# Start of an encoder kernel: modulation vectors loaded on the sync queue, tokens on the pool queue, the norm inside the second vector

### Which function is being tuned?

```python
c_act = silu(c)                                       # (1, 1024)
mod = c_act @ mod_w[i] + mod_b[i]                     # mod_w: (2, 1024, 6*1024) float32
sh_a, sc_a, g_a, sh_f, sc_f, g_f = split(mod, 6)      # six "vectors" of each layer
h = rms_norm(x, norm_g[i, 0]) * (1 + sc_a) + sh_a
qkv = h @ w_in[:, ...]                                # first projection, then attention
```

### What was edited?

The tiles of vectors 0 and 1 come on the sync queue into ten places of 512 KB: the halves of weight buffers 3 to 5, and the four `mraw` buffers. The first weight tile is asked for between the two vectors, tiles 1 and 2 behind them, tiles 3 to 5 when the places are free. The tokens come on the pool queue, which fetches vectors from the third on. The vector c is loaded in its transposed form by a DMA of its own. VectorE takes up vector 0 ahead of the copies of the bias and norm columns, and does the norm and the first low part within vector 1. The last two of the four groups of transposed tokens go to banks 2 and 3, and their transposes do not wait for the evacuation of the first two. TensorE runs idle products (on zeros, 512 columns each, into an unused bank) on events of the vectors and of the modulation. ScalarE modulates ahead of the high parts of weight tiles 1 and 2.

```diff
+FIRST = 10
...
             at = ((k // 2) * 4 + (k % 2) * 2 + post) * KC
             return vcol[:, at:at + KC]
+        first_slots = [raw[SPL + i // 2][:, i % 2 * D:i % 2 * D + D] for i in range(2 * SPL)] + [m[:, :] for m in mraw]
+
+        def first_at(m):
+
+            return m if m < FIRST else m - FIRST
+
+        def turned_bank(k, q):
+            return q if k == 0 and q >= 2 else 4 + q % 2
+
         def waits(eng, s, value):
             if not isinstance(value, int) or value > 0:
...
                         fetch(M_QKV + n * 2 + c, rr, columns(w_in, half * 512 + g * 3 * D + n * D + c * 256),
                               (KC, 256))
-            tokens = dram["x"].rearrange("o (a b c) d -> c b (o a) d", b=4, c=4)
-            for c in range(4):
-                for b in range(4):
-                    at = (c % 2 * 4 + b) * 16
-                    sp.dma_start(xs[at:at + 16, c // 2, :], tokens[c, b]).then_inc(setup, 16)
-            qkv_group(0, 0, 0, range(SPL))
-            sp.wait_ge(mod_used, 13)
-            qkv_group(0, 0, 0, range(SPL, 6))
+            def first_vector(V):
+
+                for kc in range(KC):
+                    m = KC * V + kc
+                    waits(sp, mod_used, m - FIRST + 1)
+                    sp.dma_start(first_slots[first_at(m)], dram["mod_w"][0, kc * P:(kc + 1) * P, V * D:(V + 1) * D])\
+                      .then_inc(first_landed[first_at(m)], 16)
+
+            first_vector(0)
+            qkv_group(0, 0, 0, range(1))
+            first_vector(1)
+            qkv_group(0, 0, 0, range(1, SPL))
+            for k in range(SPL, 6):
+                sp.wait_ge(mod_used, FIRST + 2 * (k - SPL) + 2)
+                qkv_group(0, 0, 0, range(k, k + 1))
             sp.dma_start(cst[:, C_DIST:NCONST], dram["consts"][:, C_DIST:NCONST]).then_inc(dist_landed, 16)
             with sp.Fori(1, NG) as g:
                 qkv_group(0, g, g)
...
                     src = dram["mod_w"][layer, kc * P:(kc + 1) * P, bass.ds(v * D, D)]
                     pool.dma_start(mraw[kc % MRAW][:, :], src).then_inc(mod_landed[kc % MRAW], 16)
-            fetch_vector(0, 0)
-            with pool.Fori(1, 6) as v:
+            tokens = dram["x"].rearrange("o (a b c) d -> c b (o a) d", b=4, c=4)
+            for c in range(4):
+                for b in range(4):
+                    at = (c % 2 * 4 + b) * 16
+                    pool.dma_start(xs[at:at + 16, c // 2, :], tokens[c, b]).then_inc(x_landed, 16)
+            with pool.Fori(2, 6) as v:
                 fetch_vector(0, v)
             with pool.Fori(0, 6) as v:
                 fetch_vector(1, v)
...
                     act.wait_ge(xT_done, 4 * k + q + 1)
                     for j in range(2):
                         kc = 2 * q + j
-                        ins = act.activation(ht[:, kc, :], bank(4 + q % 2, j * T, j * T + T), ACT.Identity,
+                        ins = act.activation(ht[:, kc, :], bank(turned_bank(k, q), j * T, j * T + T), ACT.Identity,
                                              bias=shift_of(k)[:, kc:kc + 1], scale=acol[:, k, kc:kc + 1])
                     ins.then_inc(ht_done, 1)
                 if split:
...
                 act.activation(gb[:, :], ps[:, 4 * BANK:6 * BANK], ACT.Copy).then_inc(gb_done, 1)
+            act.dma_start(vcol[:, 64:72], dram["c"].rearrange("b (k p) -> p (b k)", p=P),
+                          allow_slow_non_contiguous=True).then_inc(c_landed, 16)
             act.dma_start(rows[0:64, 0, :], dram["norm_g"].rearrange("l n (k p) -> (l n k) p", p=P)).then_inc(vectors, 16)
-            act.dma_start(rows[64:72, 0, :], dram["c"].rearrange("b (k p) -> (b k) p", p=P)).then_inc(vectors, 16)
             act.dma_start(rows[0:96, 1, :], dram["mod_b"].rearrange("l (k p) -> (l k) p", p=P)).then_inc(vectors, 16)
             act.dma_start(cst[:, 0:C_DIST], dram["consts"][:, 0:C_DIST]).then_inc(vectors, 16)
             for n, name in enumerate(("l1_q_norm_g", "l1_k_norm_g")):
                 act.dma_start(gq[:, n, :], dram[name].rearrange("(a d) -> a d", a=1).broadcast_to([P, DH]))\
                    .then_inc(setup, 16)
             act.dma_start(rw[:, :, :], dram["l1_router_w"].rearrange("(k p) e -> p k e", p=P)).then_inc(setup, 16)
-            act.wait_ge(cols, 1)
+            act.wait_ge(c_landed, 16)
             act.activation(ccol[:, :], vcol[:, 64:72], ACT.Silu).then_inc(c_act, 1)
             act.wait_ge(setup, SETUP)
+            act.wait_ge(x_landed, TOKENS)
             squares(0, [xs[:, tt, :] for tt in range(NT)])
-            for s in range(SPL):
+            high(0)
+            modulated(0)
+            for s in range(1, SPL):
                 high(s)
-            modulated(0)
             def turned_high(q, pairs):
...
                 src_ready()
                 for q in range(4):
                     if q >= 2:
-                        pe.wait_ge(ht_done, 2 * k + q - 1)
+                        if k:
+                            pe.wait_ge(ht_done, 2 * k + q - 1)
                         if after:
                             after(q - 2)
                     for j in range(2):
                         for tt in range(NT):
                             kc = 2 * q + j
-                            ins = pe.transpose(bank(4 + q % 2, (2 * j + tt) * P, (2 * j + tt + 1) * P),
+                            ins = pe.transpose(bank(turned_bank(k, q), (2 * j + tt) * P, (2 * j + tt + 1) * P),
                                                xo[:, tt, kc * P:(kc + 1) * P], ident)
                     ins.then_inc(xT_done, 1)
...
             pe.wait_ge(zeroed, 1)
             pe.wait_ge(vectors, VECTORS)
-            pe.transpose(bank(4, 0, 72), rows[0:72, 0, :], ident[0:72, 0:72])
+            pe.transpose(bank(4, 0, 64), rows[0:64, 0, :], ident[0:64, 0:64])
             pe.transpose(bank(4, 128, 224), rows[0:96, 1, :], ident[0:96, 0:96]).then_inc(turned, 1)
+            idle_products(6, [(mod_used, n) for n in range(4, KC)], 3)
             column_sums(0)
+            transpose_stream(0, lambda: (pe.wait_ge(xn_done, 2), pe.wait_ge(cols, 1)))
+            idle_products(6, [(mod_used, n) for n in range(KC + 3, 2 * KC)], 5)
             column_sums(1)
-            transpose_stream(0, lambda: (pe.wait_ge(xn_done, 2), pe.wait_ge(cols, 1)))
+            idle_products(6, ((colsum, 2), (mcol_done, 2), (acol_done, 1), (ht_done, 1)), 5)
             def out_part(k, m, sub, j, tt):
...
             def mod_tile(V, kc):
-                dve.wait_ge(mod_landed[kc % MRAW], 16 * (2 * V + kc // MRAW + 1))
-                src, c = mraw[kc % MRAW][:, :], ccol[:, kc:kc + 1]
+                c = ccol[:, kc:kc + 1]
+                if isinstance(V, int) and V < 2:
+                    m = KC * V + kc
+                    dve.wait_ge(first_landed[first_at(m)], 16 * (m // FIRST + 1))
+                    src = first_slots[first_at(m)]
+                else:
+                    dve.wait_ge(mod_landed[kc % MRAW], 16 * (2 * (V - 2) + kc // MRAW + 1))
+                    src = mraw[kc % MRAW][:, :]
                 if kc == 0:
                     waits(dve, colsum, V)
                     dve.tensor_scalar(acc[:, :], src, c, None, ALU.mult).then_inc(mod_used, 1)
...
                     dve.wait_ge(xT_done, 4 * k + q + 1)
                     for j in range(2):
                         kc = 2 * q + j
-                        ins = dve.tensor_scalar(ht[:, kc, :], bank(4 + q % 2, j * T, j * T + T),
+                        ins = dve.tensor_scalar(ht[:, kc, :], bank(turned_bank(k, q), j * T, j * T + T),
                                                 acol[:, k, kc:kc + 1], shift_of(k)[:, kc:kc + 1], ALU.mult, ALU.add)
                     ins.then_inc(htv_done, 1)
...
             y_banks = [ps[:, 2 * tt * BANK:2 * (tt + 1) * BANK] for tt in range(NT)]
             dve.memset(zb[:, :], 0.0).then_inc(zeroed, 1)
+            dve.wait_ge(c_act, 1)
+            for kc in range(KC):
+                mod_tile(0, kc)
             dve.wait_ge(turned, 1)
-            dve.tensor_copy(vcol[:, :], bank(4, 0, 72))
+            dve.tensor_copy(vcol[:, 0:64], bank(4, 0, 64))
             dve.tensor_copy(bcol[:, :], bank(4, 128, 224)).then_inc(cols, 1)
             dve.wait_ge(cols, 1)
-            dve.wait_ge(c_act, 1)
-            for V in range(2):
-                for kc in range(KC):
-                    mod_tile(V, kc)
-                if V == 0:
+            mod_store(0)
+            for kc in range(KC):
+                mod_tile(1, kc)
+                if kc == 1:
                     normalise(0, 0)
-                mod_store(V)
+                if kc == 3:
+                    low(0)
+            mod_store(1)
             modulation(0)
-            low(0)
             modulated(0)
             low_stationary(0)
             for s in range(1, SPL):
```

More of the change, by code:

```diff
@@ L15 @@
 DGE_RING = 3072
-VECTORS = 4 * 16
-SETUP = 19 * 16
+VECTORS = 3 * 16
+SETUP = 3 * 16
+TOKENS = 16 * 16
 R_CHOSEN = 13
@@ L286, in build @@
```

(3 more changed lines are left out.)

### What does the profiler show before the change?

One profiled execution on the slowest core, in us unless ns is written; L12 is line 12 of the kernel. 1 busy time (PEld: TensorE's weight loads), 2 busy tenths in 40 slices (PEclk: granted clock), 3 DMA queues, 4 the chain that ended last, 5 costly groups with the idle time before them and its releaser, 6 DMA issues. The chain is left out here.

```text
span 1867.0 us, 25871 instructions
## 1 busy us (share of the span) xinstructions
PE 1716.0 (92%) x9941; PEld 1388.2 (74%) x9941; DVE 1372.9 (74%) x1236; ACT 1087.9 (58%) x1074; POOL 51.4 (3%) x100
## 2 busy tenths in 40 slices
PE   0998998899999998989898999999999999999996
PEld 0997898679999875656676776767677766788784
DVE  4557556667776668559678887987988688898885
ACT  2344443553333345457766677777767678767773
POOL 2000000001111000000000000000000000000000
PEclk9998999899999999988899999999999999999998
DMA  9866177038887622249878998988999899999992
GB/s 298 300 236 227 58 259 261 11 123 284 311 293 260 226 83 88 84 156 360 314 288 312 336 357 296 394 317 319 364 342 365 293 351 359 385 346 340 364 346 90
DMA packets 244300, 503.84 MB, mean 270 GB/s; under 512 B 10296, under 2 KB 82144, under 8 KB 244192
## 3 DMA queue, kind: packets, MB, share of 16 engines
q1 hardware_dynamic: 228688, 451.44, 67.8%
q0 software_dynamic: 13824, 50.34, 7.3%
q10 hardware_dynamic: 1680, 0.60, 0.2%
HBM read 501.29 MB, written 1.05 MB: 269 GB/s over the span
## 5 line engine op out<-in xcount | busy, mean ns | idle before, releaser
L1404 DVE TENSOR_TENSOR wlo<-raw,whi 128x2048 fp32r<-128x2048 f32 x428 | 968.2, 2286 | 319.7 <-ACT whi L546 318.6
L546 ACT ACTIVATE whi<-raw 128x2048 fp32r<-128x2048 f32 x428 | 807.3, 1909 | 221.1 <-PE ps L863 85.5
L1225 PE MATMUL ps<-whi,ahi 128*128 128x512 f32 x896 | 300.5, 412 | 14.7 <-ACT whi L546 8.5
L1229 PE MATMUL ps<-wlo,ahi 128*64 128x512 f32 (+1 forms) x896 | 262.1, 400 | 16.6 <-DVE wlo L1404 16.5
L859 PE MATMUL ps<-ahi,whi 128*128 128x256 f32 x816 | 232.8, 285 | 2.0 <-DVE alo L1459 1.8
L863 PE MATMUL ps<-alo,whi 128*128 128x256 f32 x816 | 232.0, 284 | 0.0
L866 PE MATMUL ps<-ahi,wlo 128*128 128x256 f32 x816 | 231.8, 284 | 0.0
L1225 PEld LDWEIGHTS ps<-whi,ahi 128*128 128x128 f32 x896 | 167.9, 193 | 61.1 <-issue 24.5
L1229 PEld LDWEIGHTS ps<-wlo,ahi 128*64 128x64 f32 (+1 forms) x896 | 138.3, 157 | 91.2 <-DVE wlo L1404 28.3
L859 PEld LDWEIGHTS ps<-ahi,whi 128*128 128x128 f32 x816 | 157.5, 193 | 3.2 <-issue 3.0
L863 PEld LDWEIGHTS ps<-alo,whi 128*128 128x128 f32 x816 | 157.5, 193 | 0.3
(11 more groups left out here) (241 smaller groups left out, 2066.4 us busy)
## 6 DMA issues: line engine op xcount, KB each, us to landing
raw<-l_exp_w_gate SPq DMA_DIRECT2D x112, 1024.0 KB, 7.1
raw<-l_exp_w_up SPq DMA_DIRECT2D x112, 1024.0 KB, 7.9
raw<-l_exp_w_down SPq DMA_DIRECT2D x112, 1024.0 KB, 6.9
mraw<-mod_w POOLq DMA_DIRECT2D x96, 512.0 KB, 5.6
raw<-l_w_in SPq DMA_DIRECT2D x42, 1024.0 KB, 5.2
raw<-l_ffn_w_gate SPq DMA_DIRECT2D x14, 1024.0 KB, 5.5
raw<-l_ffn_w_up SPq DMA_DIRECT2D x14, 1024.0 KB, 6.9
raw<-l_ffn_w_down SPq DMA_DIRECT2D x14, 1024.0 KB, 6.4
```

The source lines that it names most:

```text
L546: act.activation(whi[s % SPL][:, :], raw[s % RAW][:, :], ACT.Copy).then_inc(hi_done, 1)
L1225: ins = pe.matmul(dst, stat, whi[s % SPL][:, a:a + BANK], start=start, stop=False, skip_group_check=True)
L1229: ins = pe.matmul(dst, stat, wlo[s % SPL][:, a:a + BANK], start=False, stop=stop, skip_group_check=True)
L1404: dve.tensor_tensor(wlo[s % SPL][:, :], raw[s % RAW][:, :], whi[s % SPL][:, :].bitcast(F32), ALU.subtract).then_inc(lo_done, 1)
```

### What were the times without the change?

| | |
|---|---|
| median of 3 runs | 1867.74 us (1863.61 to 1869.09) |
| profiled execution, its own time | 1868.67 us |
| its span | 1867.0 us |
| TensorE, VectorE, ScalarE busy | 92%, 74%, 58% |
| DMA in 0 to 10, 10 to 20, 20 to 30, 30 to 40 us | 212, 246, 373, 358 GB/s |
| DMA share in 50 to 60, 60 to 70, 70 to 80 us | 1.07, 0.97, 0.60 |
| TensorE busy in 0 to 50 us | 6.8 us |
| TensorE busy in 60 to 100 us | 40.0 of 40 us |
| low part of a weight tile (VectorE), high part (ScalarE) | 2.29 us, 1.91 us |
| one step of a vector (VectorE) | 1.28 us, 4.06 us for three in a row |
| norm of the tokens (VectorE, two halves) | 1.42 us |

### Faster or slower?

The edit hardly moved the run time (-0.29%).

The changed kernel takes 1861.14 us (median of 9 runs, 1858.87 to 1864.72), the kernel before 1866.57 us (9 runs, 1863.61 to 1870.86). The ratio is 0.9971, with a 95% interval of 0.9959 to 0.9982: 5.4 us faster, a little under half of the 12.2 us that were forecast. The profiled execution took 1864.72 us, the longest of the nine, and its span is 1862.2 us.

What follows compares the result with a forecast made beforehand. The start of the first product, behind two modulation vectors, and its pace were taken as the bound. First product 10 us sooner plus 2.2 us from faster first products: 12.2 us, 1855.5 us; predicted 1856 us, range 1850 to 1862.5.

Steps and rivals of the forecast that it cites:

- the landing of vector 0: Start of the preamble: about 5.8 MB at 250 to 300 GB/s, near 21 us, the last tile done at 22.
- The pace of vector 1: VectorE after vector 0's column sums: tiles almost fully landed, eight steps 10.2 us, norm 1.4, first low part 2.3, until 39.9.
- The column sums of vector 0: Between vectors 0 and 1 in the preamble: they cost 3.6 us as before, until 25.6 us.
- The column sums of vector 1: Behind vector 1: about 2 us if the idle products have raised TensorE's pace, until 42 us.
- Twenty idle products behind the second column sums: Ahead of the first product: 512 columns, 0.24 us each, holding TensorE longer than the modulation chain, until 46.8 us.
- The gain of 2.2 us from the pace of the first weight tile: First projection: its first 24 products run at 0.12 us apart instead of 0.21, 2.2 us more gained.
- No weight tile was waited for: First projection: weight tiles 1 to 5 come later in the queue, one used every 5.8 us, no wait expected.
- the way to 1871 us: Preamble, strongest other side: late c, tokens delaying the norm, slow TensorE (idle products 8.4 us), tiles 3 to 5 missed.
- a late c: Preamble, part of the strongest other side: the element-wise load of c lands late; no size of its own.

### Why was the prediction right in kind and too large?

The forecast was 1856 us, 12.2 us faster, with a chance of 0.87 for faster by over 0.3%. Measured was 1861.14 us against 1866.57, a ratio of 0.9971 (0.9959 to 0.9982): faster, inside the range of 1850 to 1862.5, but less than half of the forecast. At 0.29% it fell just short of that 0.3%, where the prediction had put a chance of 0.10.

The main cause of the 5.4 us gained is the earlier first product of the first projection (53.23 and 49.81 us in two executions, 56.85 before), and at least half of it comes from the new loads. The vector c has a load of its own, the tiles of the two vectors have ten places, and VectorE takes up vector 0 at 6.7 instead of 15.6 us and has it added up 3.3 to 4.9 us sooner. The lead is told here by how much sooner the low part of weight tile 9 starts than in the kernel before. With the loads alone, the old order of the work on TensorE and VectorE and no idle products, it was 4.65 us; with the new order of norm, low part and turns it was 5.49 us, and with the idle products (products on zeros that keep TensorE at work) 5.77 us in one execution and 9.19 us in another. The three kernels took 0.9977, 0.9977 and 0.9971 of the time before, so in whole times the last two steps are not clear of the noise.

The step that failed is one term of the sum: the landing of vector 0. The prediction took about 5.8 MB at 250 to 300 GB/s, all landed near 21 us, with vector 0 added up at 22. The amount was right, the rate was not: the engines were fully busy but moved 238 and 240 GB/s in 2 to 22 us, and the sum of vector 0 ended at 27.25 us (25.60 us in a second execution). The bounds 212 and 373 GB/s were read from stretches of the kernel before, and the middle between them was taken with no cause for it. The first 20 us of that kernel moved 212 and 246 GB/s; at those, 5.8 MB are an estimated 25 us, close to where the landings came. The tokens travelled in these early stretches, as 16 DMAs that each write 16 partitions. With the same tokens in two DMAs of 128 rows, which also reads them in another order, the rates were 325 and 363 GB/s, and the times came within 1.2 us of the forecast:

| | forecast | measured | tokens in two DMAs |
|---|---|---|---|
| vector 0 added up (VectorE), us | 22 | 27.25 | 21.21 |
| vector 1 begun | 25.6 | 30.65 | 24.41 |
| vector 1 added up | 39.9 | 45.34 | 39.09 |
| first product | 46.8 | 53.23 | 46.98 |
| lead, first pace included | 12.2 | 5.77 | 12.01 |

That the last two lines of this table agree so well is in part luck: with the tokens in two DMAs vector 0 came 0.8 us sooner than forecast and its column sums took 1.5 us less, while the 20 idle products behind the second sums took 5.8 us instead of 4.8. In the first trace of the changed kernel the first product is 6.4 us late against the forecast; 5.25 us of that stand at the end of vector 0, and most of the rest is these idle products.

The kernel with the tokens in two DMAs took 1856.3 us, 0.9945 of the time before (0.9928 to 0.9961), a gain of 10.3 us. So the tokens' form is shown to be the cause of most of what was missing: 6.0 us in the sum of vector 0 beside the first trace of the changed kernel and 4.4 us beside the second, and 4.9 us of the 6.8 in the time. This last figure is rough, as the intervals of the two ratios just touch; the slowest of its four runs (1858.04 us) was still faster than the fastest of the changed kernel's nine (1858.87 us). The Trainium skill bears on this in "SBUF — State Buffer", section "Door 1: The DMA port swizzle": the rate of a DMA depends on how many of SBUF's 16 ports its partitions reach, partitions 0 to 15 reach four, and the page gives 104 GB/s for that range against 328 for all 128, both at 1 MiB. The trace agrees in direction: while such DMAs ran beside others the sum of all was 239 GB/s (265 in the second trace), and 325 to 363 without them. That the ports are the mechanism was not tried here by itself: the two forms also differ in the size and number of the DMAs and in the rows of the source.

The other steps:

- The pace of vector 1 (14.3 us with the norm and the first low part in it) held: 14.7 us. That its tiles would have landed was not quite so: VectorE waited 1.1 and 0.5 us for the first two.
- The column sums of vector 0 took 1.95 us where 3.6 were expected, but little came of it, as VectorE then waited those 1.1 us.
- The column sums of vector 1 took 1.95 us, as forecast at the fast pace.
- Twenty idle products behind the second column sums, at 0.24 us each, 4.8 us: they held TensorE 5.8 us in the first trace, where the granted clock was 0.50 in 48 to 50 us, and 4.1 us in the second, where it stayed at 1.00. With this group left out the first product came sooner, but about 28 products ran at the slow pace. Counted from the end of vector 1 the group was worth 0.45 us in the first trace and 2.1 us in the second, and all idle products together 1.5 and 3.2 us.
- The gain of 2.2 us from the pace of the first weight tile held: the second and third product of the first weight tile stand 0.12 us apart, where they stood 0.21 us apart.
- No weight tile was waited for: the lead stayed at 5.77 us from tile 3 to tile 12, so the loss that the prediction named as the way to 1871 us, tiles 3 to 5 coming late for want of buffers, did not come; nor did a late c, which was in use at 6.4 us.

The small loads on ScalarE's queue were a rival for the late landing, since that queue took 16% of the DMA engines' time. With three of them moved behind the first weight tiles vector 0 ended at 25.48 us; five traces with them in place had it at 25.60 to 27.25 us. Those three may cost it some tenths of a microsecond, not the 4.4 to 6.0 us that the tokens' form does; the rest of that queue, still 12% of the engines' time in 2 to 22 us, was not tried.

What stays open: which of the load changes (the separate c, the ten places, the sync queue) gives the 4.65 us was not tried apart. The new order of the work was tried without idle products only. Nor was a form of the tokens tried that keeps their order and still writes 128 partitions.

### What carries over to other kernels?

A DMA rate read from a stretch belongs to the forms of the transfers in that stretch: before it is put into a sum, look at what else is in flight, and whether one of them writes only a few partitions. Here the preamble was bound by landings, and starting the consumer nine microseconds sooner brought three to five; the form of one 1 MB load beside it was worth nearly as much (4.9 us) as all of the change (5.4 us). A marker inside the run, such as the start of a fixed weight tile, tells the gain of the preamble from the differences of the clock later on, which the total times, 6 us apart within one kernel, do not. One trace is not enough for it either: two executions of the same kernel led by 5.77 and 9.19 us.

### What did the runs show of the hardware?

- The pace of TensorE at the start of two executions of one kernel can differ while its instructions are the same: behind the second column sums the granted clock was 0.50 (1.2 GHz) in 48 to 50 us in one, and 1.00 (2.4 GHz) in the other. The first product stood 7.9 us behind the end of vector 1 in the one and 6.2 us in the other.
- The granted clock reads 1.00 in the first 60 us of the kernel before and of the one without idle products, and yet their first products stand 0.21 us apart and the column sums take 3.57 us, against 0.12 and 1.95 us in the changed kernel. The spacing of the instructions tells the pace there, the clock column does not.
- The landing of the same eight tiles, with the same loads around them, varied from 25.60 to 27.25 us over five executions, at rates of 238 to 280 GB/s in 2 to 12 and 12 to 22 us.
- A load of 1,024 single elements of 4 bytes, first on its queue and among others, was in use at 6.4 us. The row form of the kernel before was in use at 15.3 us, after a turn on TensorE; but that turn waited up to 14.3 us for the constants it needs, so the two loads are not compared by themselves.
